# Two-block network on one core: another order of turns in grouped-query attention, modulation rows of up to sixteen slots turned together, and one product for both inverses of a pair

**Profiler page.** How to read it: one execution, slowest core, us unless ns; L and a number is a source line. 1 busy time by engine, 2 the same in 40 slices (tenths; PEclk the granted TensorE clock), 3 DMA queues, 4 the chain that set the end, 5 groups by cost and what they waited for, 6 DMA issues and landing times.

```text
span 3011.8 us, 40993 instructions
## 1 busy us (share of the span) xinstructions
PE 2888.2 (96%) x16528; PEld 2163.8 (72%) x16528; DVE 959.8 (32%) x1437; ACT 971.3 (32%) x1708; POOL 826.1 (27%) x648
## 2 busy tenths in 40 slices
PE   8999889999999999999988999999999999999998
PEld 6887668888888888878766777888864654444446
DVE  3505551123111121151354123212367532232325
ACT  3225452123221122242544223222355431221216
POOL 2323222334222222443222445444430300000003
PEclk7999999999999999999999999999999999999999
DMA  5124321211121221212321222232221359999991
GB/s 211 56 67 160 111 92 63 63 63 57 57 66 53 70 70 47 68 60 81 130 99 57 98 84 84 89 100 98 91 90 42 147 230 402 408 400 409 408 367 65
DMA packets 60682, 407.56 MB, mean 135 GB/s; under 512 B 7008, under 2 KB 7408, under 8 KB 16528
## 3 DMA queue, kind: packets, MB, share of 16 engines
q1 hardware_dynamic: 58400, 397.96, 35.4%
q0 software_dynamic: 1872, 6.72, 0.6%
q10 hardware_dynamic: 288, 1.16, 0.1%
HBM read 403.71 MB, written 2.10 MB: 135 GB/s over the span
## 4 chain that ended last, share of the span: by engine, by line
PE 82%; issue 8%; POOL 3%; ACT 3%; DVE 3%; DMA 1%; SPq 0%; POOLq 0%; DVEq 0%; ACTq 0%
PE ps L647 46%; PE ps L1200 7%; PE ps L1223 4%; PE ps L891 3%; POOL half_slots L1836 3%; PE ps L918 3%; PE ps L872 3%; PE ps L1242 2%; PE ps L678 2%; PE ps L1166 2%; PE ps L657 2%; PE ps L705 1%; PE ps L1278 1%; PE ps L1055 1%; DMA mod_head_low<-stream 1%
## 5 line engine op out<-in xcount | busy, mean ns | idle before, releaser
L647 PE MATMUL ps<-h_parts,half_slots 128*128 128x512 f32 (+1 forms) x5520 | 1067.5, 355 | 15.0 <-POOL half_slots L1836 14.6
L647 PEld LDWEIGHTS ps<-h_parts,half_slots 128*128 128x128 f32 x5520 | 906.6, 189 | 173.4 <-issue 13.7
L1836 POOL TENSOR_TENSOR half_slots<-ring,half_slots 128x1024 fp32r<-128x1024 f32 (+3 forms) x276 | 590.7, 2141 | 1101.6 <-ACT half_slots L1344 1101.2
L1344 ACT ACTIVATE half_slots<-ring 128x1024 fp32r<-128x1024 f32 (+3 forms) x276 | 263.2, 955 | 1251.9 <-PE ps L647 1239.1
L647 PE MATMUL ps<-hidden_parts,half_slots 128*128 128x512 f32 (+1 forms) x1584 | 305.1, 355 | 0.0
L647 PEld LDWEIGHTS ps<-hidden_parts,half_slots 128*128 128x128 f32 x1584 | 261.0, 188 | 43.6
L647 PE MATMUL ps<-y_parts,half_slots 128*128 128x512 f32 (+1 forms) x1152 | 229.2, 359 | 9.9 <-DVE y_parts L2189 9.7
L1200 PE MATMUL ps<-second_block,scratch 128*64 128x512 f32 x1024 | 223.3, 594 | 2.0 <-ACT scratch L1735 1.4
L647 PEld LDWEIGHTS ps<-y_parts,half_slots 128*128 128x128 f32 x1152 | 192.7, 191 | 44.4 <-issue 11.7
L1200 PEld LDWEIGHTS ps<-second_block,scratch 128*64 128x64 f32 x1024 | 74.6, 137 | 143.3 <-issue 143.3
L2242 DVE TENSOR_TENSOR first_block<-ps,first_block 128x768 f32<-128x768 f32 (+1 forms) x44 | 36.3, 824 | 428.5 <-PE ps L647 413.6
(11 more groups left out here) (348 smaller groups left out, 3191.4 us busy)
## 6 DMA issues: line engine op xcount, KB each, us to landing
second_block<-experts SPq DMA_DIRECT2D x192, 1024.0 KB, 9.1
ring<-stream SPq DMA_DIRECT2D x138, 1024.0 KB, 4.9
ring<-stream SPq DMA_DIRECT2D x16, 768.0 KB, 4.2
ring<-stream SPq DMA_DIRECT2D x16, 640.0 KB, 3.9
ring<-stream SPq DMA_DIRECT2D x16, 512.0 KB, 3.7
mod_head_low<-stream SPq DMA_DIRECT2D x6, 1024.0 KB, 19.6
first_block<-bias POOLq DMA_DIRECT2D x16, 384.0 KB, 4.4
second_block<-w_gate SPq DMA_DIRECT2D x4, 1024.0 KB, 5.9
```

The lines of the kernel that those rows point to most:

```text
L647: last = nc.tensor.matmul(ps[s % 2][:, a:b], part(x, s)[:, k, :], parts[y][:, tile + k, a:b], start=start and k == 0 and n == 0, stop=stop ...
L1344: act.activation(part(0, s), raw_half(s), ACT.Copy).then_inc(hi_done, 1)
L1836: nc.gpsimd.tensor_tensor(part(1, s), raw_half(s), part(0, s).bitcast(fp32), ALU.subtract)\
```

**Timings so far.**

- median of 3 runs: 3014.22 us (3012.02 to 3015.49)
- the profiled execution: its time, its span: 3013.59 us, 3011.8 us
- PE busy: 2888.2 us (96%)
- DVE, ACT, POOL busy: 959.8, 971.3, 826.1 us
- chain that ended last: PE 82%, issue 8%, POOL 3%, ACT 3%, DVE 3%
- PE busy in stretches of layer 0's attention: 106.30 of 110 us (from 235 us), 77.60 of 90 us (from 375 us)
- PE busy in stretches of layer 1's attention: 73.41 of 80 us (from 1480 us), 56.51 of 72 us (from 1560 us)
- mean granted TensorE clock: 0.982 of full speed

**Reference program.**

```python
for l in range(DEPTH):                                   # DEPTH = 2
    mod = silu_c @ w_mod[l] + b_mod[l]                   # (6 * 1024) columns, two rows: c and c_ctx
    mod_c = silu_cc @ w_mod[l] + b_mod[l]
    ...
    ya = merge_heads(na_latent(qa, ka, va, ka_c, va_c, bias, row_idx))       # neighbourhood half, 8 heads
    qb = apply_rope(rms_norm(heads(gq, GQA_Q_HEADS), q_gain[l]), cos, sin)
    k_all = jnp.concatenate([kb, kb_c], axis=2)          # 512 + 256 keys
    v_all = jnp.concatenate([vb, vb_c], axis=2)
    ob = gqa_latent(qb.reshape(b, GQA_KV_HEADS, GQA_REP, s, HEAD_DIM), k_all, v_all)   # grouped-query half
    ...

def softmax_attn(q, k, v):
    s = jnp.einsum('bgrqd,bgkd->bgrqk', q, k).astype(jnp.float32) * SCALE
    p = jax.nn.softmax(s, axis=-1).astype(v.dtype)
    return jnp.einsum('bgrqk,bgkd->bgrqd', p, v)
```

**Patch.** The groups of a wide pair are copied out by VectorE, VectorE, ScalarE (before: VectorE, ScalarE, VectorE), and in a step with a wide pair the second group is turned ahead of the weighing and the third right behind it, ahead of the modulation slot (before: both behind it). The modulation rows of up to 16 slots are summed into different rows of one PSUM area, by shifting the two conditioning columns within a block of 32 zero-padded columns, and are copied out and turned once for a group: three groups in place of 40 slots. VectorE writes the inverses of both heads spread over 2x64 columns into a tile of its own, once the last pair's product has read it, and one 128x128 product takes the place of two. The router's weights move into the memory of the padded conditioning columns.

```diff
 
 CST = {"ident": 0, "ones": 128, "blk": 256, "rot": 384, "cos": 512, "sin": 1024, "iota": 1536,
        "tri": 1600, "one": 1728, "eidx": 1856, "fold": 1892}
-NCST = 1892 + 2
+NCST = 1892 + 32
 
 
 def attention_pairs(l):
...
     return [(na, t, qb) for na in (True, False) for t in range(4) for qb in range(6 if l == 0 else 4)]
 
 
+MOD_GROUPS = [[(0, 16, 16, 1), (1, 0, 8, 2)], [(1, 16, 16, 3)]]
+
+
 LOCAL = (0, 64, 192, 256)
-EVICTS = {"na": "AV", "ctx": "V", "gqa": "VAV"}
+EVICTS = {"na": "AV", "ctx": "V", "gqa": "VVA"}
 
 
 def kind(pair):
...
         lam8 = sb("lam8", [P, 8, 4])
         vec = sb("vec", [P, NV])
         cst = sb("cst", [P, NCST])
-        sc2 = sb("sc2", [P, KD, 32])
+        sc2_rows = sb("sc2", [P, KD * 62])
+        sc2 = sc2_rows.rearrange("p (k n) -> p k n", n=62)
         mrow = sb("mod_rows", [P, 256])
         mod = sb("mod", [P, LAYERS * 48, 2])
         amod = sb("amod", [P, LAYERS * 2, KD, 2])
...
         JUNK2 = UW[:, 24576:25600]
         ssq, rss = small[:, 0, :], small[:, 1, :]
         last_ssq, last_rt = small[:, 2, :], small[:, 3, :]
+        inverses = sb("inverses", [P, 2 * HD])
         wslot = sb("wslot", [P, 1])
-        WR = sb("wr", [P, KD, NR])
-        rb = sb("rb", [P, NR])
+        WR = view(sc2_rows, 0, KD, NR)
+        rb = sc2_rows[:, KD * NR:KD * NR + NR]
 
         def token_part(x, c, q):
 
...
 
                 return lambda k: pe.wait_ge((h_lov, h_lop)[k % 2], 4 * n + k // 2 + 1)
 
-            kept = []
-
-            def mod_turn():
-
-                tile, l = kept[-1]
-                pe.wait_ge(mod_kept, len(kept))
-                for half in range(2):
-                    c = 768 + 96 * l + 2 * (tile + half)
-                    last = nc.tensor.matmul(ps[3][:, c:c + 2], mrow[:, half * P:(half + 1) * P], fold, start=True, stop=True)
-                last.then_inc(mod_turned, 1)
-
-            def mod_slot(n, tile, l, first=False):
-
-                if not first:
-                    mod_turn()
+            def mod_slot(n, j, size):
+
                 wait_slot(n)
                 w = ring[:, n % RING, :].rearrange("p (k n) -> p k n", n=256)
                 for k in range(KD):
                     g = 32 * (k % 4)
-                    last = nc.tensor.matmul(ps[3][g:g + 32, 512:768], sc2[:, k, :], w[:, k, :], start=k < 4, stop=k >= 4)
+                    last = nc.tensor.matmul(ps[3][g:g + 32, 512:768], sc2[:, k, 30 - 2 * j:62 - 2 * j], w[:, k, :],
+                                            start=j == 0 and k < 4, stop=j == size - 1 and k >= 4)
                 last.then_inc(steps, 2)
-                kept.append((tile, l))
+
+            def mod_turn(group):
+
+                l, tile, size, count = group
+                pe.wait_ge(mod_kept, HEAD + count)
+                c = 768 + 96 * l + 2 * tile
+                cols = ps[3][:, c:c + 4 * size].rearrange("p (j h n) -> p j h n", h=2, n=2)
+                for half in range(2):
+                    last = nc.tensor.matmul(cols[:, :, half, :], mrow[:, half * P:(half + 1) * P], fold[:, 0:2 * size],
+                                            start=True, stop=True)
+                last.then_inc(mod_turned, 1)
 
             def stay_busy(count, rows=ident, columns=cst[:, 0:256]):
 
...
                 NP = len(pairs)
                 g0 = G0[l]
                 slot = SLOT0[l, "mod_rest"]
-                mods = [(0, 16 + 2 * j) for j in range(16)] + [(1, 2 * j) for j in range(8)] if l == 0 else \
-                       [(1, 16 + 2 * j) for j in range(16)]
+                groups = MOD_GROUPS[l]
 
                 def scores(i):
 
...
                                              p_turned(g)[:, (half * nch + c) * P:(half * nch + c + 1) * P],
                                              start=c == 0, stop=c == nch - 1)
                     pe.wait_ge(s_ri, g + 1)
-                    for half in range(2):
-                        one = (2 * g + half) % 8
-                        last = nc.tensor.matmul(ps[3][half * HD:(half + 1) * HD, at + P:at + 2 * P],
-                                                small[:, 2, one:one + 1].to_broadcast([P, HD]), ident,
-                                                start=True, stop=True)
-                    last.then_inc(s_pv, 1)
+                    nc.tensor.matmul(ps[3][:, at + P:at + 2 * P], inverses[:, :], ident, start=True,
+                                     stop=True).then_inc(s_pv, 1)
 
                 pe.wait_ge(evac["A"], evacuated("A", 2 * SLOT0[l, "mod_rest"] - 1))
                 pe.wait_ge(g_q, 5 * (l + 1))
...
                         turn(i - 1, ready[:1])
                     if i < NP:
                         scores(i)
-                    if not wide:
+                    if wide:
+                        turn(i - 1, ready[1:2])
+                    else:
                         turn(i - 1, ready[:1])
                     if i >= 2:
                         weigh(i - 2)
+                    if wide:
+                        turn(i - 1, ready[2:])
                     if i < NP and i % 2 == 0:
-                        lm, tile = mods[slot - SLOT0[l, "mod_rest"]]
-                        mod_slot(slot, tile, lm, i == 0)
+                        j = i // 2
+                        if j == groups[0][2]:
+                            mod_turn(groups[0])
+                        mod_slot(slot, j % 16, groups[j // 16][2])
                         slot += 1
-                    turn(i - 1, ready[1:])
-                mod_turn()
+                    if not wide:
+                        turn(i - 1, ready[1:])
+                mod_turn(groups[-1])
 
 
                 nt = ntq
...
             act.dma_start(cst[:, :], consts).then_inc(inputs, 16)
             act.wait_ge(inputs, 32)
             act.wait_ge(small_ok, 2)
-            act.activation(sc2[:, :, 0:2], vcol("c2", 0, 16).rearrange("p (k n) -> p k n", n=2), ACT.Silu)\
+            act.activation(sc2[:, :, 30:32], vcol("c2", 0, 16).rearrange("p (k n) -> p k n", n=2), ACT.Silu)\
                .then_inc(silu_done, 1)
 
             def keep_mod(n):
...
                         act.activation(yn[:, :, :], ps[3][:, 2 * P * (g % 2):2 * P * (g % 2) + 2 * P], ACT.Copy)\
                            .then_inc(s_yn, 1)
                     if i < NP and i % 2 == 0:
-                        keep_mod(slot)
+                        if i // 2 + 1 in (MOD_GROUPS[l][0][2], NP // 2):
+                            keep_mod(slot)
                         slot += 1
                     if i < NP // 2 and i % (NP // 8) == 1:
                         upper_k(i // (NP // 8) + 1)
...
                         g = g0 + i - 1
                         c = 2 * g % 8
                         dve.wait_ge(s_exp, 2 * g + 2)
-                        nc.vector.reciprocal(small[:, 2, c:c + 2], small[:, 1, c:c + 2]).then_inc(s_ri, 1)
+                        if g:
+                            dve.wait_ge(s_pv, g)
+                        nc.vector.reciprocal(inverses.rearrange("p (a n) -> p a n", n=HD),
+                                             small[:, 1, c:c + 2][:, :, None].to_broadcast([P, 2, HD])).then_inc(s_ri, 1)
                     if i < NP // 2 and i % (NP // 8) == 1:
                         lower_k(i // (NP // 8) + 1)
 
 
-                dve.wait_ge(mod_turned, 32 if l == 0 else 48)
+                dve.wait_ge(mod_turned, HEAD + MOD_GROUPS[l][-1][3])
                 mod_add(l, 16, 48)
                 mod_gain(l, 1)
                 if l == 0:
```

More of the change, by code:

```diff
@@ L286, in build @@
         sinT = cst[:, CST["sin"]:CST["sin"] + NL]
-        fold = cst[:, CST["fold"]:CST["fold"] + 2]
+        fold = cst[:, CST["fold"]:CST["fold"] + 32]
         def vcol(name, i=0, n=1):
@@ L754, in head_rows @@
                     g = 32 * (k % 4)
-                    last = nc.tensor.matmul(ps[n % 2][g:g + 32, 0:256], sc2[:, k, :], w[:, k, :], start=k < 4, stop=k >= 4)
+                    last = nc.tensor.matmul(ps[n % 2][g:g + 32, 0:256], sc2[:, k, 30:62], w[:, k, :], start=k < 4, stop=k >= 4)
                 last.then_inc(steps, 2)
@@ L762, in head_turn @@
                     c = 768 + 2 * (2 * n + half)
-                    last = nc.tensor.matmul(ps[3][:, c:c + 2], HROW[n % 2][:, half * P:(half + 1) * P], fold, start=True,
+                    last = nc.tensor.matmul(ps[3][:, c:c + 2], HROW[n % 2][:, half * P:(half + 1) * P], fold[:, 0:2], start=True,
                                             stop=True)
@@ L779, in _ @@
             stay_busy(8)
-            kept += [None] * HEAD
             for l in range(LAYERS):
@@ L2765, in constants @@
     c[:, CST["eidx"]:CST["eidx"] + NR] = np.arange(NR)
-    for j in range(2):
-        c[j::32, CST["fold"] + j] = 1
+    c[i, CST["fold"] + i % 32] = 1
     c[:, CST["tri"]:CST["tri"] + P] = i[:, None] < i[None, :]
```

**After the run.** Change in run time: -1.3%.

The changed kernel takes 2973.0 us (median of 4 runs, 2972.34 to 2973.45), the kernel before 3013.12 us on the same chip: a ratio of 0.9867 (95% interval 0.985 to 0.9884), 40 us less. The forecast was 2951 us, 62 us less, with a range that began at 2938 and ended at 2972 us: the direction held, the size did not, and the time lies just above the range.

A forecast was written before the change was run, and what follows sets the result against it. The prediction took TensorE to bound both attention loops. Its terms, 27 us (gap), 20 us (modulation turns) and 16 us (inverses), summed to 63 us: 3014 - 63 = 2951 us, range 2938 to 2972 us.

The forecast's parts named there:

- the price of the inverses: On TensorE in both attention loops: 0.39 us for the inverses becomes half, 0.20 us for each of 80 pairs, 16 us.
- the gap: Ahead of a wide pair's first turn, waiting for ScalarE's copy: of 32.6 us, 27 us go with the new order.
- the chain of scores, maxima and exponentials: In wide steps without a modulation slot: second exponential ends about 4.2 us after scores began; about 5 us return as waits.
- the modulation turns: On TensorE's path in the attention loops: 37 of 40 turns go, each 0.54 us, 20 us.
- The fear of a slower kernel: VectorE's wait for the last product delays copies and maxima, each of 80 steps grows 1 us: 3031 us; slower, chance 0.02.
- wait for maxima: Neighbourhood steps, shortened on TensorE, could wait for maxima and keep some of the other parts' 36 us.

**Why the prediction was right on the direction and wrong on the size.**

**Main cause of the 40 us.** TensorE bounds most steps of both attention loops, and the new order of turns took its one regular gap out of the grouped-query half. (Where the groups are turned and which engine copies them out were changed together; no run separates the two.) Alone this order made the kernel 35.8 us faster (ratio 0.9885, 0.9868 to 0.9901); the idle time ahead of the turns, nearly all of it waiting for ScalarE's copy, fell from 32.7 us on the page before to 3.6 us on the page after, and a grouped-query step without a modulation slot fell from 5.86 to 4.61 us with the whole change. Turning the modulation rows together, alone, gave 18.4 us (0.9942, 0.9926 to 0.9959). The one product for both inverses gave nothing and took some of it back: alone it made the kernel 5.8 us slower (1.0017, 1.0008 to 1.0026, less than the 0.2% that count as slower here), and the change with it undone was 47.5 us faster than the kernel before, where the whole change was 40 us faster.

**The step that failed: the price of the inverses.** The prediction halved the 0.39 us of TensorE time that the timeline shows for the two products, 0.20 us for each of 80 pairs, 16 us. But 0.39 us is how long their records are busy, not how long they hold the next instruction back. Counted from their weight loads to those of what comes next, two products of 64 columns hold TensorE for 0.42 us, and 0.17 us of that is idle time of the loads at a change of form (the part of the array that a product uses, rows by columns): 0.25 us for both. A second such pair of products in every step, writing the same values again, made the kernel 19.6 us slower, 0.245 us for a pair at most, and 0.20 to 0.24 us longer in the 60 steps that grew; at 0.39 us for a pair it would have been 31 us. One product of 128 columns takes 0.22 us counted in the same way. So the two products run side by side, each in its half of the array's columns, and there was next to nothing to halve. The Trainium skill, TensorEngine Tiling (Array Packing), section Key Properties, says that different tiles of the array can load weights and multiply in parallel; by that rule merging two 64-column products saves no time, and this trace agrees (0.25 us for the two, 0.22 us for the one).

**What the one product adds.** It has another form (128*128) than the weighing ahead of it (128*64), and TensorE's weight loads stand idle for 0.17 us ahead of it. Where a turn comes next, which is 128*128 as well, this gap has only moved from behind the inverses to ahead of them, and 0.05 us are lost, as in most other steps; where a modulation product (128*32) or scores come next, it is one change of form more, 0.2 us in 25 steps. From the first to the last scores of both loops, the steps are 7.4 us longer than with two products (4.96 us in layer 0, 2.41 us in layer 1). The same section of the Trainium skill says that changing the tiling mode drains TensorE; the trace agrees in so far as its weight loads stand idle for 0.17 us at these changes. VectorE's reciprocal, with 0.94 us in place of 0.155 us, and its wait for the last pair's product are not the cause: with both kept and two products of 64 columns put back the kernel took 2963.07 us, against 2963.69 us with the old reciprocal. About 0.7 us of the 7.4 us are theirs, nearly all in one step, the last context pair's (3.63 us, and 2.97 us with the old reciprocal).

**The term that was too small: the gap.** The prediction gave the new order 27 us, the 32.6 us of recorded waits less 5 us that were to come back through the chain of scores, maxima and exponentials. Hardly any came back: the second exponential ends 4.15 us after the scores began, about where the prediction put it (4.2 us), and the step is 4.61 us long for TensorE's own work (forecast as 4.4 us, with 0.20 us taken off for the inverses), so the chain doesn't end last. In layer 0 the scores waited 0.9 us for exponentials, in four waits, after the change, and 2.8 us before it. These 2.8 us are not among the 32.6 us, which are waits of turns for ScalarE's copies alone, and the new order on its own took them away too: the step ahead of a context pair, which had a wait of 0.70 us, fell from 4.72 to 4.27 us. With 35.8 us measured the term was 9 us too small. The traces show 32.9 us of it in the two loops, 1.6 us of that in one step of the kernel before that ran at a lower clock; the rest stands in stages that the order does not touch.

**The term that held: the modulation turns.** 37 turns of 0.54 us, 20 us, were forecast; 18.4 us were measured alone, and the steps show 0.53 us in the neighbourhood half (4.85 to 4.32 us). What the sum left out is that the terms overlap: behind the new order's third turn, which has the same form, a modulation turn cost 0.34 us only, so taking it out there saves less. The two parts together gave 47.5 us, not 54.2 us; ten such steps account for about 2 us of the 6.7 us, and the rest, smaller than the intervals, stays open.

**The sum.** 35.8 us of order and 18.4 us of rows, less 6.7 us of overlap, less about 7.4 us for the inverses: 40 us. The error of 22 us is that of the inverses (16 us of gain forecast, a loss of about 7 us), while the gap's surplus of 9 us went for most part into the overlap. That order and rows were forecast at 47 us together and gave 47.5 us is luck: neither the gap's size nor the overlap was foreseen. The fear of a slower kernel, VectorE's new wait holding back copies and maxima by 1 us in every step, did not come true: VectorE stood waiting for that product four times, 3.4 us in all. Nor did steps of the neighbourhood half begin to wait for maxima: with the modulation rows turned together alone, those with a slot became shorter by 0.53 us of the turn's 0.54 us.

**What to carry to other kernels.**

Price a product by the time from its weight load to that of the next product, not by the busy time of its records, and look at the form of the products ahead of it and behind it: two half-width products that share the form of their neighbour can be cheaper than one full product. Where a buffer of two halves is copied out by two engines, give the copy that the next product waits for to the engine that comes free first, and put independent work between a product and its copy. Savings on one queue add up only as long as each keeps its own changes of form.

**What the runs showed of the hardware that was not expected.**

In these timelines TensorE's weight loads stand idle for 0.17 us where the form goes from 128*64 to 128*128 or to 128*32, and one such change more made a step about 0.2 us longer (4.53 us for a neighbourhood step with a slot, against 4.32 us). The gap is not a wait for the inverses: two products of 64 columns stand behind the same semaphore wait and show none. VectorE's reciprocal of 128 columns took 0.94 us, against 0.155 us for 2 columns, 6.3 ns for each column more ((944 - 155) / 126), while it copied 512 columns in 0.69 us.

One wide step of the kernel before took 9.00 us instead of 7.40 us: the mean granted clock was 0.84 and 0.82 of full speed in the two stretches of 5 us around it, so the engine ran at the lower of its two levels (1.2 GHz) for a part of them, behind a turn that had waited 1.70 us. Such a wait was not always followed by it. The three kernels with the old order of turns have four waits of 1.65 to 1.71 us each in layer 0; behind one of four the clock fell in the kernel before and in the one with the modulation rows turned together alone (also a step of 9.00 us), behind none in the one with one product alone. The kernels with the new order have no wait of that length ahead of a turn, and no such step.
